# Two-layer hybrid encoder on 8 cores: the first three output weights are asked for once the first segment's keys are turned

## The chip, the cores and the metric

The kernel runs on the 8 cores of one Trainium2 chip. Each core takes one of the 8 sequences (2048 frames of 1024 channels) and all the weights; the cores do not speak to each other. The time is the device time of the slowest core in microseconds (us).

A core has five engines with a program each: TensorE (PE, matrix products), VectorE (DVE), ScalarE (ACT), GpSimd (POOL) and SyncE (SP). They meet at semaphores. Transfers run on 16 DMA engines, which serve a software queue (GpSimd's requests, q0 in the profile) and a hardware queue (SyncE's, q1).

## The reference

Two layers, each a token mixer and a gated feed-forward part, with RMS norms ahead and residual adds behind. The change lies in the mixer of the first layer, gated linear attention with 4 heads:

```python
proj = x @ w_in                                    # q | k | v | r | gate-down
log_a = log_sigmoid(gl @ w_gate_up + b_gate) / 16
cum = cumsum(log_a) within a chunk of 64; tot = cum[last]
k_dec = k * exp(tot - cum)
upd = einsum('bnlhk,bnlhv->nbhkv', k_dec, v)
state = exp(tot) * state + upd                     # chunk after chunk
o = q_chunk @ state                                # every frame reads the state after its chunk
o = rmsnorm(o) * gn * silu(r)
x = x + o @ w_out                                  # w_out: the output weights
```

## The kernel before

**Order of the attention.** The 2048 frames are four segments of 512 and sixteen tiles of 128 (two chunks of 64 each). A first stage makes queries and decayed keys of segments 0 to 2, head by head, in an order written out by hand (`AHEAD`); segment 3 follows later. Then a loop over the 16 tiles makes values (L856, `hh` is where their weights lie) and output gates (L856, weights in `wring`), updates the state with two chunks (`update`, L887), reads it (`read`, L903), and multiplies the gated result by the output weights (L911).

**Turning the keys.** VectorE writes each key block (4 heads by 3 segments, 12 blocks of 128x512) channel-major (L1676) into spare room of `gl_s`, `gl_of`, `gl_ot` or `ffn_ga`. SyncE turns each block with a DMA transpose into `X` (L449, `turn_k`). Its first one waits until the output-gate weights (L622, four loads) have landed; the first segment's four blocks count on one semaphore, `d_kseg[0]`, which then stands at 64. TensorE's first update waits for it. The eight further blocks follow at once on SyncE's queue.

**Output weights.** `a_w_out` has eight row blocks of 128x1024 (512 KB). GpSimd asks for them in `ask_wo` (L592) into staging room: 0 and 1 into two tiles of `X`, 2 to 4 into `ffn_ga`, 5 to 7 into room that an earlier scaling has freed. VectorE scales each by `gn` into bf16 (`weight_out`, L1682).

**What stands in which order.** GpSimd: decays of segment 1 (L531), output weights 0 to 2, decays of segment 2 (two copies, L531), output weights 3 to 7 (5 to 7 wait for scalings 0 to 2), then the powers of the per-head norms (L539, L542). VectorE: the last keys (L1676), scalings 0 to 2, the state of chunk 0 (a copy of four heads, L1693), the state of chunk 1 (L1697), scaling 3, the state of chunks 2 and 3, the first gated result (L1707), scalings 4 to 7. ScalarE: value copies of tile 0 (L1284), the first output gate (L1292, with a table load ahead), casts of the chunk states for the reads (L1300), the second output gate, more casts, value copies of tile 1. TensorE: values and the first output gate of tile 0, update of tile 0, its second output gate, values of tile 1, read of tile 0, update of tile 1, output gates of tile 1, read of tile 1.

An engine's `wait_ge` holds up everything behind it in that engine's program.

Of the kernel before, what the change touches and what calls it, by code (L numbers as in the profile page):

```python
# [180 lines left out]
class Prog:  # L181
# [336 lines left out]
    def pool_program(self):  # L518
        nc = self.nc
        gp = Eng(nc.gpsimd)  # L520
# [7 lines left out]
        def decays(s, p):  # L528
            m = 2 * s + p
            gp.wait_ge(self.a_dec, m + 1)  # L530
            nc.gpsimd.tensor_copy(  # L531
                self.DEC[:, 2 * p:2 * p + 2, 8 * s:8 * s + 8],
                self.SP[m % 3].rearrange("p (c w) -> p c w", w=CW)[:, :, 0:1].rearrange("p (h c) w -> p h (c w)", c=8),
            ).then_inc(self.g_dec, 1)
# [48 lines left out]
        def ask_wo(kc):  # L583

            if kc < 2:
                gp.wait_ge(self.v_sc, 11 + kc)
            elif kc < 5:
                gp.wait_ge(self.v_k, 2 * kc + 4)
                gp.wait_ge(self.g_dec, kc + 2)
            else:  # L590
                gp.wait_ge(self.v_wo, kc - 4)
            dma(out=self.WOF[kc % 5], in_=self.a_w_out.rearrange("(j p) c -> j p c", p=128)[kc]).then_inc(self.d_wo[kc], 16)  # L592
# [34 lines left out]
            power_x(n)  # L627
        decays(1, 0)
        decays(1, 1)
        for kc in range(3):  # L630
            ask_wo(kc)
        decays(2, 0)
# [1421 lines left out]
```

## Time and profile before

| | |
|---|---|
| median of 3 runs | 1375.85 us (1374.05 to 1402.8) |
| profiled execution | 1378.0 us |
| its span, slowest core (2) | 1375.6 us |
| spans of the eight cores | 1369.4 to 1375.6 us |
| TensorE busy on core 2 | 1334.2 us (97%) |
| chain that ended last, share on TensorE | 79% |
| VectorE, ScalarE, GpSimd busy | 1029.4, 644.5, 208.6 us |

The profile is one execution; its page shows the slowest core, and the trace can be asked about all. The span runs from the first to the last instruction, the time of the run is a little longer. A row of a timeline gives start, duration, engine, line, operation, what is written and read, the count of merged instructions, and in brackets the idle time ahead and what ended it. Names with a q (SPq) are the engine's issue of DMAs; how long such a DMA takes from its issue to its landing is told by the view of one line.

### The profile page before, as it was taken

What the parts mean: (1) busy time and instruction counts of PE and PEld (TensorE: products, weight loads), DVE (VectorE), ACT (ScalarE), POOL (GpSimd) and SP (SyncE); (2) the same over time, 40 slices, a digit from 0 to 9 for tenths busy, and PEclk for the clock granted to TensorE, in tenths of its full rate; (3) what the DMA queues carried; (4) which work ended last, traced back from release to release, by engine and by line L of the source; (5) the groups of instructions that cost most, each with busy time, mean ns of one, the idle gap of its engine ahead of it and who ended that gap; (6) DMA issues with size and microseconds to landing.
All of it is one profiled execution on the core that took longest, in us unless ns stands there. A gap on an engine that the chain in (4) does not pass through costs nothing.

```text
span 1375.6 us, 20210 instructions; the slowest of 8 cores (1369.4 to 1375.6 us)
## 1 busy us (share of the span) xinstructions
PE 1334.2 (97%) x6291; PEld 603.7 (44%) x6418; DVE 1029.4 (75%) x1381; ACT 644.5 (47%) x1139; POOL 208.6 (15%) x319
## 2 busy tenths in 40 slices
PE   7979999999999999999999999999999999999997
PEld 3434444444444444444444444444444444444443
DVE  5756666567899788977795555676889888897778
ACT  6747775644530555035563333345452055503556
POOL 6212211211210121112000001000111012101200
PEclk9999999999999999999999999999999999999999
DMA  9975423925651754444565333256165166434525
GB/s 210 203 148 135 87 55 64 135 56 86 80 90 16 99 78 70 62 61 63 88 111 77 47 47 61 39 102 106 18 100 79 18 95 77 69 55 62 80 52 220
DMA packets 139641, 116.98 MB, mean 85 GB/s; under 512 B 85009, under 2 KB 118033, under 8 KB 139538
## 3 DMA queue, kind: packets, MB, share of 16 engines
q0 software_dynamic: 53552, 76.79, 37.6%
q1 hardware_dynamic: 85984, 38.90, 13.5%
q8 instruction: 54, 0.88, 0.3%
q14 instruction: 49, 0.40, 0.1%
q10 hardware_dynamic: 2, 0.00, 0.0%
HBM read 155.74 MB, written 8.39 MB: 119 GB/s over the span
## 4 chain that ended last, share of the span: by engine, by line
PE 79%; DVE 8%; issue 5%; ACT 4%; DMA 3%; POOL 1%; DVEq 0%; ACTq 0%; SPq 0%; POOLq 0%
PE PS L1002 18%; PE PS L1019 15%; PE PS L1133 13%; PE PS L1154 12%; PE PS L1081 5%; PE PS L856 5%; PE PS L1167 4%; PE PS L773 3%; PE PS L911 3%; DVE ffn_ga L1865 3%; DVE ffn_ga L1869 2%; ACT ffn_ga L1429 1%; DMA wring<-a_w_in 1%; DMA gl_ot<-gl_of 1%; DMA X<-gl_s 1%
## 5 line engine op out<-in xcount | busy, mean ns | idle before, releaser
L1002 PE MATMUL PS<-xn,wring 128*128 128x512 bf16 x1634 | 361.2, 379 | 1.6
L1002 PEld LDWEIGHTS PS<-xn,wring 128*128 128x128 bf16 x1664 | 162.7, 98 | 196.3 <-issue 0.2
L1154 PE MATMUL PS<-xn,wring 128*128 128x512 bf16 x753 | 165.1, 379 | 0.8
L1429 ACT ACTIVATE ffn_ga<-ffn_ga 128x1024 f32<-128x1024 f32 x88 | 93.0, 1057 | 151.2 <-DVE ffn_ga L1869 151.2
L1444 ACT ACTIVATE ffn_ga<-PS 128x512 f32<-128x512 f32 x72 | 42.8, 594 | 226.4 <-PE PS L1019 226.4
L1584 DVE TENSOR_TENSOR X<-X,PS 128x512 f32<-128x512 f32 x224 | 139.5, 680 | 6.7 <-PE PS L1133 6.1
L1019 PE MATMUL PS<-xn,wring 128*128 128x512 bf16 x566 | 129.7, 379 | 0.5
L1154 PEld LDWEIGHTS PS<-xn,wring 128*128 128x128 bf16 x768 | 75.1, 98 | 90.6
L1133 PE MATMUL PS<-wring,hh 128*128 128x512 bf16 x500 | 112.5, 379 | 2.4 <-DVE hh L1909 1.8
L1528 DVE TENSOR_TENSOR X<-X,PS 128x512 f32<-128x512 f32 x128 | 83.9, 681 | 29.6 <-PE PS L911 16.9
L1909 DVE TENSOR_TENSOR hh<-ffn_ga,PS 128x1024 bf16<-128x1024 f32 x52 | 63.5, 1221 | 49.7 <-ACT ffn_ga L1429 49.6
L1217 ACT ACTIVATE xtm<-X 128x1024 bf16<-128x1024 f32 x68 | 71.9, 1057 | 57.0 <-DVE X L1528 50.3
L567 POOL DMA_DIRECT2D wring<-f_w_up x40 | 22.1, 559 | 427.1 <-PE PS L1002 190.8
L1019 PEld LDWEIGHTS PS<-xn,wring 128*128 128x128 bf16 x576 | 56.3, 98 | 68.0
L1081 PE MATMUL PS<-wring,hh 128*128 128x512 bf16 x376 | 82.8, 379 | 0.4
L1133 PEld LDWEIGHTS PS<-wring,hh 128*128 128x128 bf16 x512 | 49.8, 98 | 63.1 <-issue 3.7
L580 POOL DMA_DIRECT2D wring<-f_w_up x36 | 43.5, 1443 | 197.4 <-DMA wring<-f_w_up 197.4
L1632 DVE SCALAR_TENSOR_TENSOR xtm<-X,rst,gamma 128x1024 bf16<-128x1024 f32 x48 | 61.3, 1279 | 10.4 <-ACT rst L1227 6.9
L1865 DVE SCALAR_TENSOR_TENSOR ffn_ga<-ffn_ga,gl_misc 128x1024 f32<-128x1024 f32 x44 | 56.4, 1282 | 13.9 <-ACT ffn_ga L1421 12.8
L1865 DVE SCALAR_TENSOR_TENSOR ffn_ga<-ffn_ga,vecs_sb 128x1024 f32<-128x1024 f32 x44 | 56.4, 1281 | 13.8 <-ACT ffn_ga L1421 13.0
L856 PE MATMUL PS<-wring,xn 128*128 128x512 bf16 x247 | 60.7, 386 | 2.6 <-ACT gl_v L1284 1.7
L1697 DVE SCALAR_TENSOR_TENSOR gl_s<-gl_s,gl_dec,PS 128x256 f32<-128x256 f32 x124 | 52.6, 476 | 12.7 <-PE PS L887 5.7
(162 smaller groups left out, 1909.9 us busy)
## 6 DMA issues: line engine op xcount, KB each, us to landing
wring<-f_w_up POOLq DMA_DIRECT2D x80, 256.0 KB, 8.1
wring<-f_w_up POOLq DMA_DIRECT2D x40, 512.0 KB, 8.3
wring<-f_w_down POOLq DMA_DIRECT2D x44, 256.0 KB, 8.7
X<-x SPq DMA_DIRECT2D x16, 512.0 KB, 4.6
out<-X SPq DMA_DIRECT2D x16, 512.0 KB, 2.6
wring<-b_w_in POOLq DMA_DIRECT2D x12, 512.0 KB, 8.7
X<-x POOLq DMA_DIRECT2D x8, 512.0 KB, 16.7
wring<-a_w_in POOLq DMA_DIRECT2D x8, 256.0 KB, 14.7
```

The source lines that it names most:

```text
L856: ins = mm(PS[:, b, :], XN[:, kc, i * 128:(i + 1) * 128], w(kc), start=(kc == 0), stop=(kc == KC - 1))
L1002: ins = mm(self.PS[:, b0 + t, :], w[:, gu, 2 * jb + kc // 4, kc % 4 * 128:(kc % 4 + 1) * 128], self.XN[:, kc, c:c + 512], start=(kc == 0), ...
L1019: ins = mm(PS[:, bank, :], w[:, gu, slot, k * 128:(k + 1) * 128], right(k), start=(start and k == 0), stop=(k == 3), skip_group_check=(not ...
L1081: ins = mm(self.PS[:, banks[k % 8], :], self.H[:, c, i * 128:(i + 1) * 128], self.row(("d", layer, t, c))[:, n * 512:(n + 1) * 512], start ...
L1133: ins = mm(self.PS[:, banks[q], :], left, right, start=(n == 0 and r in (0, 1, 3)), stop=(n == 3), skip_group_check=(r in (2, 4, 5, 6)))
L1154: ins = mm(self.PS[:, PBC[q % 8], :], w[:, kc, (j % 2) * 128:(j % 2 + 1) * 128], self.XN[:, kc, tt * 512:(tt + 1) * 512], start=(kc == 0), ...
L1217: scalar.activation(squared, src, AF.Square, scale=1.0 / 32.0, accum_out=ss).then_inc(self.a_ss, 1)
L1429: self.nc.scalar.activation(A[:], A[:], AF.Silu).then_inc(self.a_silu, 1)
L1528: self.nc.vector.tensor_tensor(xs, xs, self.PS[:, b, :], ALU.add).then_inc(self.v_add, 1)
L1584: vector.tensor_tensor(xs, xs, self.PS[:, banks[q], :], ALU.add).then_inc(self.v_add, 1)
L1865: self.nc.vector.scalar_tensor_tensor(A[:], G[:, 1:1025], self.vcol("f_conv%d1" % layer, j), A[:], ALU.mult, ALU.add).then_inc(self.v_t1, 1)
L1909: vector.tensor_tensor(self.H[:, hj, hh * 1024:(hh + 1) * 1024], A[:], self.PS[:, bu:bu + 2, :], ALU.mult).then_inc(self.v_h, 1)
```

## The change

One wait is added to GpSimd's program, ahead of the requests for output weights 0 to 2. `d_kseg[0]` counts the four transposes of the first segment's keys, 16 each.

```diff
         decays(1, 0)
         decays(1, 1)
+        gp.wait_ge(self.d_kseg[0], 64)
         for kc in range(3):
             ask_wo(kc)
         decays(2, 0)
```

No instruction is added, taken away or put elsewhere in any engine's program.

## Rows read from the trace of the kernel before

**Rows 1.** Spans and mean granted TensorE clock of the cores.

```profile
core 2: 1375.6 us, clock 0.997
...
core 7: 1372.9 us, clock 0.996
```

**Rows 2.** Chain of waits in order of time, core 2: start, us, what.

```profile
72.96 8.39 DMA X<-gl_s
```

**Rows 3.** Timeline of TensorE, core 2 (first three rows), then core 7.

```profile
81.49 0.90 PE L887 MATMUL PS<-gl_v,X 64*128 64x256 bf16 x8 [4.19 <-DMA X<-gl_s]
...
89.85 0.61 PE L887 MATMUL PS<-gl_v,X 64*128 64x256 bf16 x8 [0.26 <-ACT gl_v L1284]
...
96.10 0.63 PE L903 MATMUL PS<-gl_sb,X 128*64 128x256 bf16 x8 [2.08 <-ACT gl_sb L1300]
...
79.83 0.61 PE L887 MATMUL PS<-gl_v,X 64*128 64x256 bf16 x8
...
86.55 0.61 PE L887 MATMUL PS<-gl_v,X 64*128 64x256 bf16 x8 [0.27 <-ACT gl_v L1284]
```

**Rows 4.** Stretches of core 2: us, busy PE PEld DVE ACT POOL, PEclk, DMA, GB/s.

```profile
82.00:84.00 2.00, 2.00 (x8) 0.59 (x5) 1.42 (x4) 0.62 (x1) 0.00 (x0) 0.50 1.02 395
...
96.00:98.00 2.00, 1.90 (x15) 1.03 (x16) 2.00 (x4) 0.95 (x4) 0.00 (x0) 1.00 0.17 33
```

**Rows 5.** Timeline of VectorE, core 7.

```profile
75.43 1.41 DVE L1682 TENSOR_SCALAR hh<-X,vecs_sb 128x1024 bf16<-128x1024 f32 x2
...
80.55 1.42 DVE L1693 COPY gl_s<-PS 128x256 f32<-128x256 f32 x4 [3.05 <-PE PS L887]
```

**Rows 6.** Timeline of SyncE's issues, core 2, then core 7.

```profile
67.82 6.39 SPq L449 DMA_TRANSPOSE X<-gl_s  x4
...
68.20 5.61 SPq L449 DMA_TRANSPOSE X<-gl_s  x4
```

**Rows 7.** L449, third and fourth transposes to landing: cores 2, 7, 0.

```profile
DMA to landing us min/median/max: 6.7/7.6/8.4
...
L449 SPq DMA_TRANSPOSE X<-gl_s x2: 1182/1187/1192, 71.3 to 72.6; - x2
...
DMA to landing us min/median/max: 5.1/5.1/5.1
...
DMA to landing us min/median/max: 3.1/3.6/4.1
```

**Rows 8.** L622, third and fourth output-gate loads to landing: cores 2, 1, 7.

```profile
DMA to landing us min/median/max: 33.0/34.6/36.3
...
DMA to landing us min/median/max: 31.8/32.7/33.6
...
DMA to landing us min/median/max: 32.6/33.9/35.1
```

**Rows 9.** Timeline of GpSimd, core 7, two requests of the later batch.

```profile
76.95 1.19 POOL L592 DMA_DIRECT2D X<-a_w_out  x2
```

**Rows 10.** L592 to landing: core 0 third; cores 7, 5 later batch (max).

```profile
DMA to landing us min/median/max: 6.4/6.4/6.4
...
DMA to landing us min/median/max: 8.1/8.7/9.3
...
DMA to landing us min/median/max: 11.5/11.9/12.4
```

**Rows 11.** Timeline of ScalarE, core 7.

```profile
81.82 1.13 ACT L1300 CAST gl_sb<-gl_s 128x512 bf16<-128x512 f32 x2
...
84.42 0.62 ACT L1300 CAST gl_sb<-gl_s 128x512 bf16<-128x512 f32 x1 [0.16 <-DVE gl_s L1697]
...
85.82 0.59 ACT L1284 CAST gl_v<-PS 128x512 bf16<-128x512 f32 x1 [0.30 <-PE PS L856]
```

**Rows 12.** DMA queues of core 7, 73 to 90 us: packets, MB, share.

```profile
q0 software_dynamic: 720, 2.62, 57.8%
q1 hardware_dynamic: 5592, 1.35, 55.3%
```

## The prediction

> **What bounds the kernel now.** I read the page first: the chain that ended last lies on TensorE for most of the span, 79% by the table above, so a change counts only if it moves a moment for which TensorE waits. Then the spans of the cores: core 2 sets the profiled execution with 1375.6 us, core 7 follows with 1372.9 [rows 1]. Then the chain of waits of core 2 around the moved loads: it has one long DMA piece there, the turning of the keys, 8.39 us [rows 2]. TensorE's own order shows what that does [rows 3]: the first state update (L887) of core 2 starts at 81.49 after 4.19 us of idleness, the second at 89.85, 8.36 us later; on core 7 the first starts at 79.83 without any idleness named, the second at 86.55, 6.72 us later. The difference of 1.64 us between 8.36 and 6.72 is the clock: right behind core 2's gap the granted clock is 0.50, the lower level of 1.2 GHz, while it stayed at 1.00, 2.4 GHz, behind the 2.08 us gap before 96.10 [rows 4]. So core 2 lost 4.19 + 1.64 us to the keys, and core 7 nothing. From L887's second start to the end of the span core 7 needs 1286.3 us and core 2 1285.7 (spans less starts): core 2, which enters 3.3 us later, gets next to nothing of it back, so I count a microsecond lost ahead of that start in full.
>
> **What the change moves.** One wait is added on GpSimd, ahead of the first output weight. It ends when all four first-segment key blocks are turned. Nothing is added to compute. Behind it on GpSimd stand three load requests, two copies of decays, five more requests. Nobody needs the decays soon; VectorE needs the first three weights before its first state copy (L1693), since three scalings (L1682) stand ahead of it in its program. Now those scalings run early, from 75.43 on core 7, and VectorE then waits for TensorE until 80.55 [rows 5]. That is the cover which the change spends.
>
> **The gain.** SyncE can turn keys only once the output-gate weights have landed. Call its first key transpose P: 67.8 on core 2, 68.2 on core 7 [rows 6]. An issue takes 1.19 us on core 7 once the first is out [rows 7], so undisturbed the fourth goes at P + 3.7, with 0.1 for the rest. From there it took 8.4 us on core 2, 5.1 on core 7, and 3.1 on core 0, where no weight load was being moved at that time [rows 7]. I take 3.1, since that is what the change brings about everywhere: keys ready at P + 6.8, which on core 2 is 74.6 in place of 81.4. Core 2's wait and its clock loss go. Bounds: 3.1 is the lower end, 5.1 (nothing gained on core 7) the upper.
>
> P itself may come earlier. The last output-gate load took 36.3 us on core 2, where the output weights were asked for earliest, and 33.6 on core 1 [rows 8]; core 7's took 35.1. If its queue is not shared with what the change delays, up to 1.5 us go on core 7. I take 1.0; the lower end is 0.
>
> **The price.** GpSimd sees the keys at P + 6.8, adds about 0.3 us for its first request, and asks for the third 1.3 us later (two requests took 1.19 us [rows 9]): P + 8.4. How long until the third lands, in the company of the eight other key transposes, is not in the trace. The nearest rows: 6.4 us for the third load on core 0 now, asked for largely ahead of the transposes; 9.3 for the third of the later batch on core 7, in the middle of them but behind a load more; 12.4 at worst, on core 5 [rows 10]. I take 8.0, between the first two, and keep 6.4 and 12.4. The scaling adds 0.7. So L1693 can start at P + 17.1. With P = 67.2 on core 7 that is 84.3 in place of 80.55: 3.8 us late. Of this 0.7 is absorbed: the first cast (L1300) needs half of L1693's copies, ready at 81.26, but starts at 81.82, since ScalarE had a gate to finish, which leaves 0.4 after the 0.2 of a signal; and the second value copy waited 0.30 us for TensorE, which will be early [rows 5, 11]. So the second update is 3.1 us late on core 7. On core 2 L1693 starts at 83.9 (P = 66.8) and the second update 5.3 us behind it (core 7's 6.0 less the 0.7), at 89.2, against 89.85 now: 0.65 us gained.
>
> TensorE then stands idle ahead of its first read (L903). The last cast ahead of it ends at 85.04 on core 7, 4.5 us behind L1693, and 0.4 earlier once ScalarE's slack is used; with 0.2 for the signal the read starts 4.3 us behind L1693, at 88.6. TensorE is done with the values at about 85.7, since the second value copy, which waited for it, starts at 85.82 [rows 11]: a gap of 2.9 us, more on a core whose weights come later. That lies between the gap that cost clock (4.19) and the one that did not (2.08) [rows 3, 4]. I charge 1.2 us, somewhat under the 1.64 measured, because a part would hide in the 2.08 us wait ahead of the next read; bounds 0 and 1.64.
>
> **The sum.** Core 7: 1372.9 + 3.1 + 1.2 = 1377.2 us. Core 2: 1375.6 - 0.65 + 1.2 = 1376.2. The slowest core goes from 1375.6 to 1377.2. The profiled execution took 1378.0 us for its span of 1375.6, that is 2.4 more, so the sum gives 1379.6. The median of the runs shown, 1375.85, lies 2.15 us below the profiled execution; it is what core 7's span plus 2.4 gives (1375.3), as if core 2's mishap were rare. The sum does not rest on that mishap, so I keep **1379.6 us**, 3.7 above the median and 0.3%.
>
> The loads share the DMA engines with the transposes, and core 7's two queues show at what rates, between 73 and 90 us: 1.35 MB in the hardware queue, which holds the transposes, took 55.3% of 17 us, 9.4 us or 144 GB/s, and 2.62 MB of weights took 57.8%, 9.8 us or 267 GB/s [rows 12]. The Trainium skill ("Advanced Engine Details and Errata", X-Bar Transpose) says that transposing DMAs on this chip are as fast as regular ones; these rows disagree, with little over half the rate. By that rule the company of the transposes would be cheap, the third load would land near its 6.4 us, and the time would be rival (a)'s.
>
> **Rivals.**
> (a) The loads are cheap to delay. The third lands within about 6.4 us of its request, P is 1.5 us earlier, the clock holds: L1693 at 66.7 + 8.4 + 6.4 + 0.7 = 82.2 on core 7, 1.65 late, 0.95 after the slack; 1373.9 + 2.4 = 1376.3. For it: core 0's 6.4. The rule named above leads here too. Against it: asked for beside transposes, the third of the later batch needed 9.3 and 12.4 us.
> (b) Faster. The third load lands under the cover. The deciding point on core 7 is a landing by 80.5 (80.55 + 0.7 - 0.74), that is at most 5.4 us from a request at P + 8.4 with P at 66.7. Then every core keeps its schedule, core 2 loses its wait, and the slowest is core 7 with 1372.9: 1375.3 us, 2.7 below the profiled execution and 0.5 below the median. A shorter turning of the keys than 3.1 us, or transposes that yield to loads, would do it. Against it: no third load landed in under 6.4 us in the rows.
> (c) Much slower. Keys still take 5.1 us, P does not move, the third load takes 12.4: L1693 at 68.2 + 3.7 + 5.1 + 1.6 + 12.4 + 0.7 = 91.7 on core 7, 10.5 late after the slack, plus 1.2: 1384.6 + 2.4 = 1387.0. The fourth to eighth weights would then also press on the scalings ahead of the first additions.
>
> **How the numbers follow.** Forecast 0.55, (a) 0.18, (b) 0.17, (c) 0.10. For the range I reach down to 1374.5, which takes in (a) and most of (b), and up to 1384, which leaves out (c). A measurement of this kernel tells some 2% from no change, 27.5 us; none of the cases comes near it, so within 2% has 0.98, faster by more 0.01, slower by more 0.01. The sign is what I am less sure of: about 0.75 for a time above the median before.
>
> **What would show it.** In the changed profile the requests of the first three output weights (L592) stand behind the landing of the fourth key transpose, near 75 us; that transpose takes some 3 us to land on all cores; TensorE's first update waits for no DMA; VectorE's L1693 waits for a DMA into X or ffn_ga and starts near 84 instead of 80.5; TensorE has a new gap of 3 to 4 us ahead of the first L903, perhaps with a clock of 0.50 behind it. Wrong would be: VectorE has scaled three weights before TensorE's first update ends (then b), a first update that still waits for keys (then the loads were not what slowed them), or a gap that is given back before the feed-forward part starts.

## The result, and the profile after

The changed kernel takes 1388.86 us, median of 9 runs (1381.28 to 1632.61), where the kernel before takes 1375.85. That median counts disturbed executions too, which the comparison leaves out: of the others the changed kernel's median is 1384.8 us, and the ratio is 1.007, interval 1.0053 to 1.0087. The change costs 7 to 12 us. By a bound of 2% that is no change; by its interval it is clearly slower. The forecast of 1379.6 us had the sign and less than half of the size, and its range ended at 1384.0.

The spans of the cores in the changed kernel's profiled execution (columns as in [rows 1]):

```profile
core 1: 1387.3 us, clock 0.992
core 2: 1379.1 us, clock 0.995
...
core 7: 1377.2 us, clock 0.993
```

Not one core's mishap, then: core 2, which nothing unusual befell, needs 3.5 us more than the slowest core before [rows 1] and 6.2 more than core 7 before. Lines behind the change stand one further down, so L887 is now L888, L1693 is L1694.

From the page, which shows the slowest core, now core 1: busy time, then the share of each engine in the chain that ended last:

```profile
PE 1347.2 (97%) x6418; PEld 605.2 (44%) x6418; DVE 1029.7 (74%) x1381; ACT 644.7 (46%) x1139; POOL 207.3 (15%) x319
...
PE 75%; DVE 7%; DMA 6%; issue 5%; ACT 4%; SPq 2%; POOL 1%; DVEq 0%; ACTq 0%; POOLq 0%
```

VectorE, ScalarE and GpSimd are as busy as before. TensorE on core 1 has 13.0 us more than on core 2 before, for the same matrix products. A mean clock of 0.992 in place of 0.997 makes about 6.7 of that, by my estimate (0.5% of 1347); the two are different cores, and I did not follow the rest. The chain lies 75% on TensorE, where it was 79.

**TensorE.** Its timeline on core 2 (columns as in [rows 3]):

```profile
79.84 0.61 PE L888 MATMUL PS<-gl_v,X 64*128 64x256 bf16 x8
...
91.44 1.07 PE L904 MATMUL PS<-gl_sb,X 128*64 128x256 bf16 x8 [5.69 <-ACT gl_sb L1301]
92.43 1.03 PE L888 MATMUL PS<-gl_v,X 64*128 64x256 bf16 x8
...
100.26 0.63 PE L904 MATMUL PS<-gl_sb,X 128*64 128x256 bf16 x8 [2.08 <-ACT gl_sb L1301]
...
106.11 0.61 PE L888 MATMUL PS<-gl_v,X 64*128 64x256 bf16 x8
```

Put this beside core 7 before, whose first update began at 79.83 as well [rows 3]. The first update again waits for nothing, so the keys are in time. But the second update comes 12.59 us behind the first, not 6.72: TensorE stood idle for 5.69 us ahead of its first read. From the second update to the third it is 13.68 us, where both cores of [rows 3] needed 12.09 to 12.10.

**GpSimd, and how long its requests took.** The timeline of GpSimd, core 2; the third row is the landing of its fourth key transpose (L449), the fourth that of weights 1 and 2 (L592, the third weight is the maximum):

```profile
74.97 1.15 POOL L592 DMA_DIRECT2D X<-a_w_out  x2 [11.36 <-DMA X<-gl_s]
76.08 0.55 POOL L592 DMA_DIRECT2D ffn_ga<-a_w_out  x1
...
DMA to landing us min/median/max: 2.4/2.4/2.4
...
DMA to landing us min/median/max: 9.1/9.6/10.2
```

The wait does what it says: 11.36 us on GpSimd, ended by the keys. With no weight load beside it the fourth block needs 2.4 us here, and 2.4 or 2.5 on five cores more (4.2 and 4.3 on cores 0 and 4). The third weight then needs 10.2.

The last three requests, for weights 5 to 7, wait for scalings 0 to 2. Since these are late, the requests are late too. Three more rows of the same timeline:

```profile
84.73 0.92 POOL L592 DMA_DIRECT2D X<-a_w_out  x1 [6.24 <-DVE hh L1683]
86.08 0.53 POOL L592 DMA_DIRECT2D X<-a_w_out  x1 [0.44 <-issue]
87.66 0.53 POOL L592 DMA_DIRECT2D ffn_ga<-a_w_out  x1 [1.05 <-DVE hh L1683]
```

In the kernel before core 2 sent these three from 74.36 to 75.53. So one late landing, that of the first three weights, delays both the state copy and the last loads.

**VectorE**, timeline of core 2:

```profile
83.42 0.75 DVE L1683 TENSOR_SCALAR hh<-X,vecs_sb 128x1024 bf16<-128x1024 f32 x1 [7.89 <-DMA X<-a_w_out]
84.78 0.75 DVE L1683 TENSOR_SCALAR hh<-X,vecs_sb 128x1024 bf16<-128x1024 f32 x1 [0.60 <-DMA X<-a_w_out]
86.34 0.76 DVE L1683 TENSOR_SCALAR hh<-ffn_ga,vecs_sb 128x1024 bf16<-128x1024 f32 x1 [0.81 <-DMA ffn_ga<-a_w_out]
87.03 1.40 DVE L1694 COPY gl_s<-PS 128x256 f32<-128x256 f32 x4
```

Before, the scalings ran at 75.43 and VectorE waited for TensorE [rows 5]. Now TensorE's update is done at 80.45, and its result lies there until 87.03 behind three scalings that wait for their weights. 76.08 + 10.2 = 86.3 is where the third begins; the copy follows 0.7 later, and the first read 4.4 behind the copy.

**The clock.** Stretches of core 2 (columns as in [rows 4]):

```profile
88.00:90.00 2.00, 0.00 (x0) 0.00 (x0) 1.72 (x6) 1.91 (x4) 0.19 (x1) 0.74 1.37 307
90.00:92.00 2.00, 0.56 (x6) 0.59 (x8) 1.03 (x2) 1.83 (x4) 0.00 (x0) 0.50 0.81 312
...
94.00:96.00 2.00, 2.00 (x7) 0.71 (x5) 1.90 (x6) 1.21 (x5) 0.91 (x2) 0.55 1.32 167
96.00:98.00 2.00, 2.00 (x11) 0.78 (x8) 0.34 (x1) 1.10 (x2) 0.32 (x1) 1.00 0.41 70
```

The granted clock falls from 1.00 (2.4 GHz) to 0.50 (1.2 GHz) during the gap and is back shortly before 96. The read at 91.44 takes 1.07 us in place of 0.63 and the update 1.03 in place of 0.61.

**All cores.** Taken from the same timelines on each core, in us: from the first update to the first state copy; the gap ahead of the first read; from each update to the next; from the fourth update to the first product of the feed-forward part; from the first update to the end.

| | copy | gap | 1 to 2 | 2 to 3 | 3 to 4 | 4 to FF | 1 to end |
|---|---|---|---|---|---|---|---|
| before, median core | 0.72 | 0 | 6.72 | 12.09 | 11.68 | 166.7 | 1291.3 |
| before, core 2 | 1.01 | 0 | 8.36 | 12.09 | 11.68 | 167.9 | 1294.1 |
| change, median core | 6.67 | 5.19 | 12.08 | 14.18 | 11.67 | 166.8 | 1299.3 |
| change, core 7 | 2.71 | 1.24 | 7.88 | 17.56 | 11.68 | 166.7 | 1298.1 |
| change, core 1 | 6.23 | 4.74 | 11.63 | 14.07 | 14.89 | 172.8 | 1307.5 |

Of the median core's 8.0 us, 5.4 lie before the second update, 2.1 between the second and third, and 0.5 behind. Before, the medians are almost every core's own values, to 0.01 us up to "3 to 4" and to 0.3 us behind it. The exceptions are core 2 and, with a "4 to FF" of 168.3, core 7.

**Cores 7 and 1 lose in another way.** Core 7 has its first weights early, copies only 2.71 us behind its update and keeps the clock, and yet it loses 5.5 us between updates 2 and 3. Its VectorE and TensorE:

```profile
81.81 1.41 DVE L1694 COPY gl_s<-PS 128x256 f32<-128x256 f32 x4
...
95.63 1.66 DVE L1708 SCALAR_TENSOR_TENSOR gl_of<-PS,ffn_ga,gl_sr 128x256 bf16<-128x256 f32 x4 [3.67 <-DMA X<-gl_ot]
```

```profile
86.23 0.63 PE L904 MATMUL PS<-gl_sb,X 128*64 128x256 bf16 x8 [1.24 <-ACT gl_sb L1301]
...
96.65 6.23 PE L857 MATMUL PS<-hh,xn 128*128 128x512 bf16 x16 [2.78 <-DVE gl_of L1708]
```

The first gated result (L1708) waits 3.67 us for a key block of a later segment, then TensorE waits for it, and a clock of 0.50 follows. Core 1 is the slowest; from its chain of waits (start, us, what):

```profile
88.09 5.73 SPq L449
...
93.91 8.31 DMA X<-ffn_ga
...
102.29 5.79 DMA gl_ot<-gl_of
```

SyncE is held up in issuing its last key blocks, 4.0, 4.4 and 5.7 us for three of them where an undisturbed issue takes 1.19 (single issues of 5.9 and 6.4 us stand in the kernel before too, on cores 1 and 5), the last lands at 102.2, and only then can it turn the first gated result, which the second waits for: 5.41 us on VectorE at 108.24. Core 1 has a further stall that no other core of this execution has to that extent. Its VectorE, then SyncE's request for that turning:

```profile
273.59 1.66 DVE L1708 SCALAR_TENSOR_TENSOR gl_of<-PS,ffn_ga,gl_sr 128x256 bf16<-128x256 f32 x4 [8.88 <-DMA gl_ot<-gl_of]
```

```profile
257.63 3.14 SPq L468 DMA_TRANSPOSE gl_ot<-gl_of  x1
```

That costs core 1 the 6.0 us by which its "4 to FF" exceeds the median. Stalls of this kind, at 260 to 285 us, befell single cores of nearly all kernels below. They cost 1.2 and 1.6 us on cores 2 and 7 of the kernel before, and 5.1 to 8.6 us on one core each of e3, e6, e7, e8, e9 and e12. Chance decides which core has one. Whether the change makes it likelier, these runs don't settle.

### The profile page after: what moved, and what is told of

The parts are those of the page before. It is cut to its first block, busy times and chain, and to the rows that moved or that the text cites. A ratio compares the mean times of both kernels' runs of the same rounds, so it can differ in the third digit from the quotient of the medians.

```text
span 1387.3 us, 20338 instructions; the slowest of 8 cores (1374.3 to 1387.3 us)
## 1 busy us (share of the span) xinstructions
PE 1347.2 (97%) x6418; PEld 605.2 (44%) x6418; DVE 1029.7 (74%) x1381; ACT 644.7 (46%) x1139; POOL 207.3 (15%) x319
## 4 chain that ended last, share of the span: by engine, by line
PE 75%; DVE 7%; DMA 6%; issue 5%; ACT 4%; SPq 2%; POOL 1%; DVEq 0%; ACTq 0%; POOLq 0%
PE PS L1003 18%; PE PS L1020 15%; PE PS L1134 12%; PE PS L1155 12%; PE PS L1082 5%; PE PS L1168 4%; PE PS L857 4%; PE PS L912 3%; DVE ffn_ga L1866 3%; DMA wring<-a_w_in 2%; SPq L449 2%; DVE ffn_ga L1870 2%; DMA gl_ot<-gl_of 2%; PE PS L774 1%; ACT ffn_ga L1430 1%
## 5 line engine op out<-in xcount | busy, mean ns | idle before, releaser
L912 PE MATMUL PS<-hh,gl_ot 128*128 128x512 bf16 x256 | 60.4, 391 | 5.4 <-DVE gl_of L1708 5.4
```

The source lines that it names most:

```text
L912: ins = mm(PS[:, b, :], self.OT[i % 2][:, kc, :], self.WO[:, kc, n * 512:(n + 1) * 512], start=(kc == 0), stop=(kc == KC - 1))
```

## Experiments

Every kernel ran in five rounds against the kernel before on the same chip: e1 to e4 on one, e5 to e8 on a second, e9 to e12 on a third. Only e9 has the unchanged change beside it; elsewhere a ratio is set against 1.007 and 1.0052 across chips. The theories when they began: the late state copy, held by the three scalings, is the cost of the first two columns that rose; the clock behind the gap is the third; the key blocks that now share the DMA engines with the late weights are the cost on cores 1 and 7. The rival to the last is that these are mishaps without a cause in the change; the rival to the second is that TensorE would have waited as long at full clock. Results of all, in the columns of the table above (median of the cores of the profiled execution, column by column), with the ratio. For e11 cores 2 and 3 are left out, since their granted clock was 0.81 throughout this stretch, which tells nothing of the kernel:

| kernel | ratio (interval) | copy | gap | 1 to 2 | 2 to 3 | 3 to 4 | 1 to end |
|---|---|---|---|---|---|---|---|
| e1 wait, scalings late | 1.0045 (1.0023 to 1.0067) | 0.72 | 0 | 6.72 | 12.10 | 13.22 | 1294.1 |
| e2 no wait, scalings late | 0.9999 (0.9983 to 1.0014) | 0.72 | 0 | 6.72 | 12.09 | 11.68 | 1291.3 |
| e4 wait ahead of weight 3 | 1.0003 (0.9984 to 1.0022) | 0.72 | 0 | 6.72 | 12.10 | 11.69 | 1291.4 |
| e5 change, filler in the gap | 1.0059 (1.0035 to 1.0082) | 7.58 | – | – | – | – | 1299.3 |
| e6 change, weights 3 to 7 small | 1.0038 (1.0018 to 1.0058) | 5.75 | 4.28 | 11.16 | 14.10 | 11.67 | 1297.8 |
| e7 = e1 and e6 | 0.9985 (0.9969 to 1.0001) | 0.72 | 0 | 6.72 | 12.14 | 11.68 | 1291.5 |
| e8 weights 3 to 7 behind all keys | 1.0001 (0.9981 to 1.0020) | 0.72 | 0 | 6.72 | 12.10 | 12.43 | 1293.1 |
| e9 the change again | 1.0052 (1.0035 to 1.0068) | 6.48 | 5.00 | 11.89 | 13.66 | 12.13 | 1300.4 |
| e10 change, weights 0 to 2 small | 1.0000 (0.9983 to 1.0016) | 1.55 | 0.08 | 6.76 | 12.10 | 11.69 | 1292.6 |
| e11 wait ahead of weight 2 only | 1.0015 (0.9996 to 1.0034) | 3.74 | 2.26 | 8.91 | 12.10 | 11.69 | 1293.6 |
| e12 wait for two segments | 1.0080 (1.0056 to 1.0105) | 12.44 | 10.96 | 17.85 | 14.00 | 11.67 | 1304.2 |

**e1: the change, with scalings 0 to 3 behind the second chunk's state**, so that no copy stands behind them.

```diff
-        for kc in range(3):
-            weight_out(kc)
         state(0, 0)
         state(0, 1)
-        weight_out(3)
+        for kc in range(4):
+            weight_out(kc)
```

> The changed kernel (wait kept), with VectorE's scalings of output weights 0 to 2 moved from ahead of the state copy of chunk 0 to behind the state of chunk 1. Theory A, the scalings carry the delay: the state copy (L1694) starts 0.7 to 0.8 us behind TensorE's first update again, where the changed kernel's starts 5 to 9 us behind it; the gap ahead of the first read (L904) goes, and a typical core ends near 1371 to 1373 us, against 1377 with the change and 1371 before: a ratio of 0.999 to 1.002 to before. Theory B, the cost sits in the DMA queues, since late weights and key transposes starve each other whatever VectorE does: the first gated result or the scalings of weights 4 to 7 wait for a DMA instead, and a typical core still ends above 1375, a ratio over 1.003.

Measured 1.0045. The held copy is gone on every core (0.72, no gap), and between updates 2 and 3 six cores need 12.1 to 12.3 us again, so it and the clock belong together. Cores 2 and 6 need 14.39 and 13.73, behind a gap of 2.68 and of 2.08 us. By the ratio more than half of the time stayed. VectorE of core 0 shows where:

```profile
82.87 1.42 DVE L1694 COPY gl_s<-PS 128x256 f32<-128x256 f32 x4 [5.03 <-PE PS L888]
...
99.87 0.75 DVE L1683 TENSOR_SCALAR hh<-X,vecs_sb 128x1024 bf16<-128x1024 f32 x1 [2.75 <-DMA X<-a_w_out]
...
105.87 1.66 DVE L1708 SCALAR_TENSOR_TENSOR gl_of<-PS,ffn_ga,gl_sr 128x256 bf16<-128x256 f32 x4 [3.66 <-DMA gl_ot<-gl_of]
```

The move is itself a new cost: weights 5 to 7 need the room that scalings 0 to 2 free, so on this core they are now asked for from 88 us and land until 101. The last key, in their company, lands at 91 to 103 over the eight cores, where it was 88 to 95 in the kernel before. Each theory was part right, and e1 alone can't say how much of its remainder belongs to the change.

**e2: the same move without the wait.** The diff of e1 on the kernel before; this line of the change is not there:

```diff
-        gp.wait_ge(self.d_kseg[0], 64)
```

> The kernel before (no wait), with the same move of the scalings of weights 0 to 2 behind the state of chunk 1. It shows what the move costs alone. Theory A: the scalings (2.1 us) go into VectorE's 2.4 us of waiting ahead of the state of chunk 2, which already holds 0.75 us of scaling 3, so the second update's successors move by 0 to 0.5 us: ratio 1.000 to 1.001. Theory B: weights 5 to 7 are asked for some 8 us later, against the last key transposes, and the first gated result or its turning waits: ratio 1.002 to 1.004.

Measured 0.9999, all columns as before. The move is free while the weights are early. What e1 lost needs the wait; whether it also needs the move, e2 can't say.

**e3: the change, with 16 idle matrix products ahead of the first read.** It leaves no work out.

```diff
         def read(i):
+            if i == 0:
+                pe.wait_ge(self.a_r, 2)
+                for _ in range(16):
+                    mm(PS[:, 0, :], self.mask[:, 0:128], self.mask[:, 0:512], start=True, stop=True)
```

> The changed kernel with 16 matrix products of 128x512 of no use (3.5 us at the full clock) on TensorE ahead of its first read, in a bank that the read overwrites; nothing else differs. Theory C, a part of the loss is TensorE's clock behind the gap of 4 to 6 us: the granted clock stays at 1.00, the stretch from the second update to the third goes from 13.6 to 14.4 us back to about 12.1, and a typical core ends 1.5 to 2.2 us earlier than with the change. Rival: the slower clock was hidden under the wait for the casts, and the stretch and the time do not move (under 0.5 us).

A mistake of mine. The second gate that the products wait for stands behind the casts in ScalarE's program, so they came behind the gap, not in it. TensorE of core 0:

```profile
90.15 6.42 PE L897 MATMUL PS<-gl_mask 128*128 128x512 bf16 x16 [4.23 <-ACT gl_sr L1297]
```

6.42 us, most of them at a clock of 0.50, ratio 1.0077 (1.0058 to 1.0096). It tells nothing of the theories; e5 repeats it.

**e4: from the kernel before, the wait ahead of weight 3 in place of weight 0.**

```diff
         decays(2, 0)
         decays(2, 1)
+        gp.wait_ge(self.d_kseg[0], 64)
         for kc in range(3, 8):
             ask_wo(kc)
```

> The wait for the first segment's keys moved three requests further: weights 0 to 2 are asked for as before, weights 3 to 7 only once the keys are turned. Theory A: the cover of scalings 0 to 2 is intact, weight 3 is needed only at 84 us, so no core pays; the state copy starts 0.8 us behind the first update on all cores, a typical core ends at 1371, and a core whose keys were late (core 2 before, with 81.4) gains: ratio 0.998 to 1.000. Theory B: any weights pushed later starve the later key transposes: the last key lands later than 90 us, and the first gated result or its turning waits on some core: ratio 1.001 to 1.004.

Measured 1.0003. No core waits for keys, none has a late copy. Five weights may be held back until the keys are there for nothing; the cost hangs on the first three, and protecting the keys gives no time that can be measured. Core 6 shows something else, a clock loss behind the ordinary gap of 2.08 us; its TensorE, then the stretch:

```profile
93.71 1.06 PE L904 MATMUL PS<-gl_sb,X 128*64 128x256 bf16 x8 [2.08 <-ACT gl_sb L1301]
```

```profile
94.00:96.00 2.00, 2.00 (x12) 0.78 (x9) 2.00 (x5) 0.95 (x4) 0.00 (x0) 0.50 0.35 68
```

**e5: the filler of e3 once more**, 20 products that wait only for the first output gate.

```diff
-                pe.wait_ge(self.a_r, 2)
-                for _ in range(16):
+                pe.wait_ge(self.a_r, 1)
+                for _ in range(20):
```

> The changed kernel with 20 matrix products of 128x512 of no use (4.3 us at the full clock) on TensorE ahead of its first read. Unlike the first filler they wait only for ScalarE's first gate, long done, so they start as soon as TensorE has made the values of tile 1, inside the gap. Theory C, the clock behind the gap costs time: the granted clock stays at 1.00 between 84 and 98 us, the stretch from the second update to the third goes from 13.6 to 14.4 us back to about 12.1, a typical core ends 1.5 to 2.2 us earlier than with the change (near 1375), ratio to before 1.004 to 1.006. Rival: the clock loss is hidden by other waits, and the ratio stays at 1.007.

Measured 1.0059. The table leaves its columns open since the cores fall into two kinds. TensorE of core 0, then of core 5, then core 5's clock:

```profile
86.53 4.48 PE L897 MATMUL PS<-gl_mask 128*128 128x512 bf16 x20
93.02 0.63 PE L908 MATMUL PS<-gl_sb,X 128*64 128x256 bf16 x8 [2.01 <-ACT gl_sb L1305]
```

```profile
99.63 0.63 PE L908 MATMUL PS<-gl_sb,X 128*64 128x256 bf16 x8 [2.08 <-ACT gl_sb L1305]
100.19 5.31 PE L857 MATMUL PS<-hh,xn 128*128 128x512 bf16 x16
```

```profile
100.00:102.00 2.00, 2.00 (x11) 0.72 (x6) 2.00 (x4) 1.41 (x6) 0.00 (x0) 0.58 0.42 79
```

On core 0, and on 1 and 4, the clock stays at 1.00 and updates 2 and 3 lie 12.09 to 12.10 us apart: all 2.1 us of that column ("2 to 3") were clock. On cores 5 and 7 the clock keeps up behind the first gap and falls behind the next, which is the usual 2.08 us long; on cores 2 and 6 it falls behind the second update already, with 3.33 and 1.91 us of idleness left behind the filler. All four need 13.77 or 13.78. Core 3 needs 16.07, 2.25 of them a wait for its first gated result. So the loss is real, but on half of the cores the filler only moved it or made it a little smaller. The time does not show a gain: 1.0059 lies between the change's two ratios, and a typical core stood at 1378.6 where the expectation had 1375.

**e6: the change, with weights 3 to 7 loaded in 64 of their 1024 columns**, the first three in full. This tests the company that late weights give the last keys.

```diff
-            dma(out=self.WOF[kc % 5], in_=self.a_w_out.rearrange("(j p) c -> j p c", p=128)[kc]).then_inc(self.d_wo[kc], 16)
+            n = 1024 if kc < 3 else 64
+            dma(out=self.WOF[kc % 5][:, 0:n], in_=self.a_w_out.rearrange("(j p) c -> j p c", p=128)[kc][:, 0:n]).then_inc(self.d_wo[kc], 16)
```

> The changed kernel, with only 64 of the 1024 columns loaded of output weights 3 to 7 (the rest of these weights is left out), so that weights 0 to 2 are nearly alone with the key transposes. Theory A, the held state copy is one part: it still starts 4 to 7 us late and the gap ahead of the first read stays; a typical core ends at 1374 to 1376. Theory B, the second part is the company of late weights and late keys: the twelfth key block lands before 92 us, where it landed at 96 to 102 us with the change, the waits for a DMA ahead of the first and second gated result (3.7 and 5.4 us on cores 7 and 1) are gone, and the slowest core comes down to 1377 to 1379: ratio 1.003 to 1.004. If the ratio stays at 1.007, B is wrong and all lies in the held copy.

Measured 1.0038. Landing of core 1's twelve key transposes from 60 to 97 us, in the changed kernel and then in e6:

```profile
DMA to landing us min/median/max: 2.4/6.6/20.3
```

```profile
DMA to landing us min/median/max: 2.4/3.7/8.9
```

In e6 all twelve have landed by 86 to 91 us, and neither of the first two gated results waits for a transfer on any core. With those loads in full behind the wait three of eight cores wait, by up to 5.41 us in the changed kernel, 4.53 in e9 and 5.09 in e10. So the stalls of cores 7 and 1 near 95 and 108 us have their cause in those loads. What this cost is worth in time is not settled: the interval of 1.0038 overlaps both of the change's, and a typical core of e6 stood at 1378.1, over the 1374 to 1376 expected. The late copy and its clock loss are there as before (5.75, 14.10), with one exception. Core 3 reads behind a gap of 3.58 us, and its clock stays at 1.00:

```profile
91.81 0.63 PE L905 MATMUL PS<-gl_sb,X 128*64 128x256 bf16 x8 [3.58 <-ACT gl_sb L1302]
```

**e7: the edits of e1 and e6 together**, both diffs as above.

> The wait kept, VectorE's scalings of weights 0 to 2 moved behind the state of chunk 1, and 64 of 1024 columns loaded of weights 3 to 7 (the rest left out): both suspected costs taken away at once. If theories A and B together are the whole of it, the slowest core is at or below the kernel before: a typical core at 1370 to 1371.5, ratio 0.998 to 1.000, with no idle time of TensorE over 0.5 us ahead of the second update. If something else of the wait costs, the ratio stays above 1.002.

Measured 0.9985 (0.9969 to 1.0001). The wait is still there, with GpSimd asking as late as in the changed kernel, and the whole cost is gone. On core 1, TensorE reads without waiting, as before:

```profile
79.56 0.61 PE L889 MATMUL PS<-gl_v,X 64*128 64x256 bf16 x8
...
85.39 0.63 PE L905 MATMUL PS<-gl_sb,X 128*64 128x256 bf16 x8
```

So nothing else of the wait costs: with the held copy, its clock loss and the late loads beside the last keys taken away, no loss is left. This kernel leaves out most of five loads, so it is no faster version of the real one, and no run has the kernel before with the same loads small: a gain from loading less could hide a small rest.

**e8: from the kernel before, weights 3 to 7 asked for once all twelve key blocks are turned**, scaling 3 moved to scalings 4 to 7. It would gain if the keys' company alone mattered.

```diff
         decays(2, 1)
+        gp.wait_ge(self.d_kseg[2], 64)
         for kc in range(3, 8):
             ask_wo(kc)
...
-        weight_out(3)
...
-                for kc in range(4, 8):
+                for kc in range(3, 8):
                     weight_out(kc)
```

> A try for a faster kernel, from the kernel before: weights 0 to 2 asked for as before, weights 3 to 7 only when all twelve key blocks are turned, and scaling 3 moved to the scalings 4 to 7 behind the first gated result. Theory: with no weights beside them the twelve keys land by about P + 17.5, 85 us, in place of 90, no core waits for a key, weights 3 to 7 land at 93 to 95, just when VectorE scales them; a typical core ends at 1370.5 to 1371.5 and the slowest loses its mishaps: ratio 0.997 to 0.999. Rival: the weights land after 95, the scalings wait and hold the second gated result: ratio 1.001 to 1.004.

Measured 1.0001, between the two expectations. The keys are quick (the twelfth lands at 85 to 88 us), and on five cores the second gated result is held 0.4 to 2.3 us by the scalings instead, as the rival has it. A gain can't be measured.

**e9: the change again**, on the chip of e10 to e12.

> The changed kernel once more, on the same chip as the three beside it, so that they can be set against it. Ratio 1.005 to 1.008. In each core the state copy (L1694) starts 4 to 9 us behind TensorE's first update, and from the second update to the third it takes 13.5 to 14.4 us.

Measured 1.0052 (1.0035 to 1.0068), which can't be told from the first time, as the intervals overlap. The columns up to "2 to 3" repeat within 0.6 us, though single cores leave the expected ranges (copy 2.99 to 9.61, "2 to 3" 12.10 to 14.45). "3 to 4" is new: 12.6 to 14.0 on cores 0, 1, 3 and 5, where the twelfth key lands at 97 to 104 us. On core 3, for one, SyncE turns the first gated result only at 103.37, once that key has landed. So the late keys were no mishap of the first profile. Over all the runs compared the median core stands at 1379.1 us (first time 1377.0), the median of their slowest cores at 1382.0 (1383.0); the kernel before has 1372.2 and 1376.2 beside it.

**e10: the change, with weights 0 to 2 loaded in 64 columns**, 3 to 7 in full: e6 with the condition turned round.

```diff
-            n = 1024 if kc < 3 else 64
+            n = 64 if kc < 3 else 1024
```

> The changed kernel, with only 64 of the 1024 columns loaded of output weights 0 to 2 (the rest is left out); weights 3 to 7 in full. Theory A, the delay is the time in which 1.5 MB of weights land beside the transposes: now the third lands 2 to 3 us after its request, before 79 us, the scalings run under the cover, the state copy starts 0.7 us behind the first update on nearly all cores, and the ratio is 0.999 to 1.001. If the wait itself costs (GpSimd reaching its later work late), the ratio stays over 1.003.

Measured 1.0000 (0.9983 to 1.0016). With small weights most copies are nearly in time (median 1.55), so it is the landing of those three loads that the change has to pay for. Two cores stay late, 1 by 4.48 and 5 by 3.28 us: there the keys were turned only at 79.0 and 77.8, with P at 69.3 and 69.2, and even small loads then came behind the cover. Weights 3 to 7 are loaded in full behind the wait here, and cores 1, 4 and 6 wait 3 to 5 us for a transfer ahead of a gated result ("3 to 4" of 15.20, 12.65 and 15.65). Yet the ratio is 1.0000. So the late landing of the first three weights is the root of what can be measured, and the late keys by themselves add too little to show in the ratio.

**e11: the wait ahead of weight 2 alone.**

```diff
         for kc in range(3):
+            if kc == 2:
+                gp.wait_ge(self.d_kseg[0], 64)
             ask_wo(kc)
```

> The wait moved two requests on, ahead of output weight 2: weights 0 and 1 are asked for as in the kernel before. Theory A with the queue in front of the third as its main term: alone it lands some 4.5 to 6 us after its request, as first loads of the changed kernel did, at 79 to 82 us; the state copy is 1 to 3 us late, TensorE's gap stays under 3 us and the clock at 1.00: ratio 1.001 to 1.003. Rival: one load fares as badly beside the transposes as three (8 us and more), ratio 1.005 or more.

Measured 1.0015 (0.9996 to 1.0034), between nothing and the change: one late load comes sooner than the third of three (copy 3.74 in place of 6.48), gaps of 1.4 to 3.7 us, and a clock loss on two of the six cores (gaps of 2.82 and 3.74 us; none behind 2.67).

**e12: the wait for the second segment's keys**, later by some 5 us.

```diff
+        gp.wait_ge(self.d_kseg[1], 64)
         for kc in range(3):
             ask_wo(kc)
```

> The dose raised: the first three requests wait for the keys of the first two segments, eight transposes in place of four. Undisturbed these land at P + 11.2 in place of P + 6.8, so the requests come 4 to 5 us later. If a microsecond of the third landing is a microsecond of the end, the ratio rises by 0.003 to 1.009 to 1.011. Rival: the loads then meet only four transposes and land in less time, or part of it is given back: ratio 1.006 to 1.008.

Measured 1.0080 (1.0056 to 1.0105), under the expectation but with an interval that reaches it. Copy and gap grow by 6 us over e9. Over the runs compared its median core grows by 5.1, the slowest by 5.5: a later landing goes through almost in full. The clock does not: 14.00 from update 2 to 3, no more than in the change. TensorE of core 0 and its clock:

```profile
98.91 1.06 PE L904 MATMUL PS<-gl_sb,X 128*64 128x256 bf16 x8 [12.21 <-ACT gl_sb L1301]
```

```profile
98.00:100.00 2.00, 1.09 (x10) 0.74 (x12) 0.50 (x1) 1.51 (x3) 0.00 (x0) 0.50 1.03 401
```

A gap of 12.21 us costs the same 2 us of clock as one of 5.

## Why the prediction was wrong, by its own steps

**What bounds the kernel: right.** A microsecond lost ahead of the second update counts almost in full: in e12 6.0 us more of delay made the median core 5.1 us longer.

**Keys: right in the sum, by two errors that offset each other.** Landing was put at P + 6.8; it was P + 6.4 to 8.3, median 6.9. The fourth issue came at P + 3.9 to 4.9 (3.7 predicted), and its landing took 2.4 or 2.5 us on six cores (3.1 predicted: on core 0, from which that was read, the third weight was still landing until 71.6). No core's first update waits for them. What the step protects against is worth nothing in the median, as the prediction suspected (core 2's mishap "rare"): e4 protects the keys without the price, and measures 1.0003.

**P 1.0 us earlier: failed.** Across the cores P came a median of 12.4 us ahead of the first update before and 12.0 with the change; the sum put it at 12.6 for core 7 (67.2 against 79.83). Counted from the span's start the median P did come earlier in the first profile, 66.6 after 67.5, but the first update came 0.6 earlier as well, and in e9 P was 68.7. No run shows that delaying the weights brings the output-gate weights forward.

**Third landing: a little too small.** It was 8.0 from its request, with 6.4 and 12.4 as bounds; measured 6.8 to 10.2, median 8.4, mean 8.6. The request came 1.8 behind the keys (1.6 predicted). With the keys, up to 1.5 us over their term on cores 0 and 4, the copy started at P + 18.6 in the median (predicted 17.1). With the P term that is 6.67 us behind the first update where 4.5 was predicted, 2.2 short: several small errors on the same side, none of them outside its bounds. From there on the working held: the second update 5.4 behind the copy (5.3 predicted), and the gap 1.5 less than the copy's delay (1.6).

**The clock: outside its bounds.** With a gap of 5.2 in place of 2.9 us it cost 2.1 us (14.18 less 12.09), where 1.2 was charged with 1.64 as the upper end. Taking the end from the one core that had shown a loss [rows 3] was too narrow; nothing was absorbed by the next wait, which was again 2.08 us.

**Late key blocks: put at nothing in the sum.** The prediction counted what the transposes do to the weights and not what the later weights do to the transposes. It also did not follow that weights 5 to 7 wait for scalings 0 to 2, and so move with them. The last five key blocks land at 90 to 102 us in place of 86 to 95, and cores 7 and 1 paid with waits of 3.67 and 5.41 us, which e6 removes.

**The slowest core.** The sum took core 7's span, added its terms, and left out that another core may have a mishap. Nor was core 7 free of one: 1.6 us of its 1372.9 were a stall near 260 us, which the six cores under it did not have. In the runs of the first comparison the slowest core lies 6.0 us over the median core (1383.0 against 1377.0); in the kernel before it is 2.9 to 4.0. The kernels with all loads behind the wait range from 2.9 (e9) to 5.7 (e1), so how much of the 6.0 is chance and how much the late loads stays open.

Against the 1384.8 us of the runs compared the forecast is 5.2 us short. Of it 2.2 come of the later copy and 0.9 of the clock; the remaining 2.1 are what is left over for late keys, the stall near 270 us and the spread of the cores, which the runs don't divide further. Rival (c), 1387.0 us, came nearer in time, and its "P does not move" was right; its 5.1 us for the keys and 12.4 for the third load were not.

**On the transposes.** Weights and key transposes do slow each other: with few weights beside them the twelve blocks of core 1 land 2.4 to 8.9 us from issue, with all of them 2.4 to 20.3. The Trainium skill ("Advanced Engine Details and Errata", X-Bar Transpose) calls transposing DMAs as fast as regular ones. The 144 against 267 GB/s of [rows 12] do not bear that out for transposes beside weight loads. The landing in the changed kernel, 8.4 us rather than 6.4, speaks against the rival that followed from it. The Trainium skill ("DMA: Bandwidth & Descriptors", Issuing engines are not separate DMA queues) says that the DMAs of all issuing engines run on the same 16 engines and interleave. The trace agrees: GpSimd's loads stretch SyncE's transposes, 20.3 us from issue to landing at worst with them and 8.9 with few of them, both on core 1.

## What to carry to other kernels

Before a load is delayed to make room for another, find the instruction that waits for it and everything that stands behind it in that engine's program; the cover is what counts from the new landing, in the company that it will then have. Here the scaled weights themselves were not due for long, and yet a state copy stood behind their scalings, and so did the requests for three more weights. A gap in TensorE is charged with the clock behind it, and the loads moved back are charged to the transfers that they now meet. On eight cores, where the slowest sets the time, a prediction starts from the spread of all cores, not from one or two of them.

## What the hardware showed that was not expected

- The clock loss behind a gap was not in proportion to it: 2.1 us behind 5 us of idleness, 1.9 behind 11 (e12). Gaps of 1.24 and 1.51 us ahead of the first read (core 7 of the change, core 1 of e9) were followed by none, and neither were 2.67 us on core 4 of e11 and 3.58 on core 3 of e6, while 2.82 on core 5 of e11 was. So the length of the gap alone does not decide.
- The ordinary gap of 2.08 us, which every core has ahead of the second read, is mostly followed by a clock of 1.00, but not always: the clock was 0.50 behind it on core 6 of e4, 0.58 on core 5 of e5, and the same 1.6 to 1.7 us were lost on core 7 of e5 and core 2 of e10.
- A key transpose of 128x512 with no weight load beside it mostly lands 2.4 us from its issue, in the company of weight loads up to 20.3. SyncE's issue of one takes 1.19 us undisturbed, and up to 5.73 in the change and 6.41 in the kernel before.
- Away from waits for DMAs the eight cores repeat each other to 0.01 us (6.72, 12.09 and 11.68 between updates). What separates the cores of one execution here is the landing of transfers, and the clock behind the waits that they cause.
